# A ring of nine row buffers in place of eight for an expert gather, with a smaller descriptor reserve

## The edit

The ring gets a ninth buffer of 2048 floats per partition. [...] The number of rows that are chosen ahead of the others stays 8 and gets a name of its own. Counts that assumed that the ring divides the 256 gathers are worked out by buffer. One wait on a cleared tile (`zeroed`) is taken out with its signal.

```diff
@@ -121,7 +121,14 @@
 GROUPS = S // G
 ROUNDS = 2 * GROUPS
 GATHERS = ROUNDS * TOPK
-RING = 8
+RING = 9
+FIRST_ROWS = 8
+
+
+def uses(b, upto):
+    return len(range(b, upto, RING))
+
+
 BATCH = 2
 SLOTS = GATHERS // BATCH
 PER_GROUP = 2 * TOPK // BATCH
@@ -208,7 +215,7 @@
         hc_halo = sb("hc_halo", [P, 4, 2])
         dots = sb("dots", [P, 2, BATCH])
         gel = sb("gel", [P, 2, BATCH])
-        arena = sb("arena", [P, 34308])
+        arena = sb("arena", [P, 34308 + 2048])
         ps = ctx.enter_context(nc.psum_tensor("ps", [P, 8, 512], F32))
 
         def col(name, i=0, n=1):
@@ -240,6 +247,7 @@
 
 
         ring = [area(2048 * b, 2048) for b in range(6)] + [wring[:, 2, 4 * i:4 * i + 4, :].rearrange("p k n -> p (k n)") for i in range(2)]
+        ring.append(area(34308, 2048))
 
         def row(n):
 
@@ -428,7 +436,7 @@
                     sp.wait_ge(sem("chain_done"), 1)
                 elif (t, u) in ((2, "cv_g0"), (2, "cv_g1")):
                     for b in (6, 7) if u == "cv_g0" else (0, 1):
-                        sp.wait_ge(sem(f"row_free{b}"), GATHERS // RING)
+                        sp.wait_ge(sem(f"row_free{b}"), uses(b, GATHERS))
                 elif before and before[-1][1].startswith("cv_ab"):
                     sp.wait_ge(sem("pairs"), PAIR_NO[1, "gt7"] + 1)
                     if u in ("pl_v0", "pl_v1"):
@@ -479,7 +487,7 @@
                 b = n % RING
                 if n % TOPK == 0:
                     pool.wait_ge(sem("routed"), n // TOPK + (2 if n else 1))
-                elif n == RING:
+                elif n == FIRST_ROWS:
                     pool.wait_ge(sem("routed"), 2)
                 if n >= RING:
                     pool.wait_ge(sem(f"row_free{b}"), n // RING)
@@ -1141,7 +1149,8 @@
 
             def tokens_out(q):
 
-                act.wait_ge(sem(f"row_free{(2 * TOPK * (q + 1) - 1) % RING}"), 2 * TOPK * (q + 1) // RING)
+                n = 2 * TOPK * (q + 1) - 1
+                act.wait_ge(sem(f"row_free{n % RING}"), n // RING + 1)
                 if q >= 2:
                     aux_ready(act, f"back{q - 2}")
                 go(act.copy(ysb[q % 2], acc_ps(q)), "y_tok")
@@ -1393,7 +1402,6 @@
                 step()
                 tile_copy("Y64", Y, "Y_ready")
                 step()
-                need(act, "zeroed", t + 1)
                 tile_ready(act, f"intraT.{t}")
                 for n in (slice(0, CHUNK), slice(CHUNK, P)):
                     ins = act.copy(intraT[n, :, n], tile_chunks(f"intraT.{t}")[n])
@@ -1683,14 +1691,14 @@
                     done(V.tensor_tensor(gate[:, r * TOPK:(r + 1) * TOPK], gexp, gsum.broadcast_to([P, TOPK]), ALU.mult))
                 elif step == 15:
                     so_far()
-                    first = 0 if r else RING
+                    first = 0 if r else FIRST_ROWS
                     post(V.scalar_tensor_tensor(out=idx[:, r * TOPK + first:(r + 1) * TOPK], in0=picked[:, 0, first:], scalar=float(KEYS),
                                                 in1=picked[:, 1, first:], op0=ALU.mult, op1=ALU.add), "routed")
 
             def first_rows():
 
 
-                E = RING
+                E = FIRST_ROWS
                 halves = all_scores[:, 0:2 * KEYS].rearrange("p (s n) -> p s n", s=2)
                 hot8 = spare[:, 0:2 * E * E].rearrange("p (s j a) -> p s j a", s=2, j=E)
                 B2, B4 = [P, E, E], [P, 2, E, E]
@@ -2022,7 +2030,7 @@
                 next_power(2)
                 go(V.tensor_tensor(off32, Y, mask("off32"), ALU.mult))
                 go(V.memset(T_full, 0.0))
-                go(V.memset(intraT, 0.0), "zeroed")
+                go(V.memset(intraT, 0.0))
                 step()
                 tile_ready(dve, f"TT2.{t}")
                 gather_up("TT2", T_T, ALU.add, "TT_ready")
@@ -2461,7 +2469,7 @@
         "units": units, "grp": grp, "mod": mod,
         "uv": np.concatenate([a["expert_u"][0], a["expert_v"][0]], axis=1),
     }
-    nc = bacc.Bacc("TRN2", target_bir_lowering=False, num_devices=1)
+    nc = bacc.Bacc("TRN2", target_bir_lowering=False, num_devices=1, dynamic_dma_scratch_size=4096)
     args = [nc.dram_tensor(f"{n}_dram", v.shape, mybir.dt.from_np(v.dtype), kind="ExternalInput").ap() for n, v in arrays.items()]
     out = nc.dram_tensor("out", (P, KB, S), F32, kind="ExternalOutput").ap()
     build(nc, *args, out)
```

## The computation

```python
def peer_ffn(xn, w_query, sub_keys, expert_u, expert_v):
    bsz, seq, d = xn.shape
    q = (xn @ w_query).reshape(bsz, seq, PEER_HEADS, 2, PEER_HALF)
    scores = jnp.einsum("bshpd,hpnd->bshpn", q, sub_keys).astype(jnp.float32)
    s_top, i_top = lax.top_k(scores, PEER_TOPK)
    cand = (s_top[..., 0, :, None] + s_top[..., 1, None, :]).reshape(
        bsz, seq, PEER_HEADS, PEER_TOPK * PEER_TOPK)
    cand_idx = (i_top[..., 0, :, None] * PEER_KEYS + i_top[..., 1, None, :]).reshape(
        bsz, seq, PEER_HEADS, PEER_TOPK * PEER_TOPK)
    best, pos = lax.top_k(cand, PEER_TOPK)
    idx = jnp.take_along_axis(cand_idx, pos, axis=-1)
    gates = jax.nn.softmax(best, axis=-1).astype(xn.dtype)

    n_blk = (bsz * seq) // PEER_BLOCK
    sel = PEER_HEADS * PEER_TOPK
    xb = xn.reshape(n_blk, PEER_BLOCK, d)
    ib = idx.reshape(n_blk, PEER_BLOCK, sel)
    gb = gates.reshape(n_blk, PEER_BLOCK, sel)

    def block(args):
        xt, it, gt = args
        u = expert_u[it]
        v = expert_v[it]
        act = jax.nn.gelu(jnp.einsum("td,ted->te", xt, u), approximate=False)
        return jnp.einsum("te,ted->td", gt * act, v)

    y = lax.map(block, (xb, ib, gb))
    return y.reshape(bsz, seq, d)
```

## Baseline

| | |
|---|---|
| time, median of 3 runs | 1154.52 us (1153.68 to 1156.94) |
| profiled execution, its own time | 1155.37 us |
| its span | 1153.5 us |
| busy: PE, DVE, ACT, POOL | 917.8, 776.7, 366.2, 311.7 us |
| all transfers | 402.58 MB, mean 349 GB/s |
| software queue (gathers and one set of weights) | 40,320 packets, 293.62 MB |
| hardware queue (other weights) | 10,432 packets, 105.61 MB |
| gathers L490, first and last issue | 213.9 and 935.2 us |

### One profiled run, no edit

How to read it: one execution, slowest core, us unless ns; L and a number is a source line. 1 busy time by engine, 2 the same in 40 slices (tenths; PEclk the granted TensorE clock), 3 DMA queues, 4 the chain that set the end, 5 groups by cost and what they waited for, 6 DMA issues and landing times. The chain is left out here.

```text
span 1153.5 us, 20274 instructions
## 1 busy us (share of the span) xinstructions
PE 917.8 (80%) x8026; PEld 712.2 (62%) x8026; DVE 776.7 (67%) x2086; ACT 366.2 (32%) x918; POOL 311.7 (27%) x284
## 2 busy tenths in 40 slices
PE   6999999786887785777244447998887668999998
PEld 6998788775666573565111225786554314988887
DVE  5766746788898775855388978788786665953411
ACT  2511111236222232221011131686673108543100
POOL 0001000233343332423244545434544420000000
PEclk9999999899897898897555568998989568999999
DMA  9988796999999999999999999999999977343201
GB/s 356 420 358 329 256 386 249 424 420 424 393 421 422 420 424 421 420 423 422 424 422 420 417 419 421 414 404 420 420 403 419 422 324 287 143 173 110 74 1 37
DMA packets 51854, 402.58 MB, mean 349 GB/s; under 512 B 5808, under 2 KB 8368, under 8 KB 9392
## 3 DMA queue, kind: packets, MB, share of 16 engines
q0 software_dynamic: 40320, 293.62, 61.9%
q1 hardware_dynamic: 10432, 105.61, 22.5%
q10 hardware_dynamic: 1008, 2.06, 0.5%
HBM read 400.22 MB, written 1.05 MB: 348 GB/s over the span
## 5 line engine op out<-in xcount | busy, mean ns | idle before, releaser
L490 POOL DMA_INDIRECT arena<-uv_dram,arena x194 | 227.0, 1170 | 344.2 <-PE ps L696 274.4
L1807 DVE CUSTOM_DVE_ANT_0 arena<-arena 128x1024 f32<-128x1024 f32 x194 | 234.6, 1223 | 88.6 <-DMA arena<-uv_dram,arena 82.7
L696 PE MATMUL ps<-arena 128*32 128x256 f32 x1552 | 135.6, 479 | 157.1 <-DVE arena L1843 157.1
L696 PEld LDWEIGHTS ps<-arena 128*32 128x32 f32 x1552 | 47.6, 127 | 227.4 <-DVE arena L1843 191.1
L1248 ACT ACTIVATE gel<-dots 128x2 f32<-128x2 f32 x128 | 26.0, 203 | 403.2 <-DVE dots L1807 375.7
L544 PEld LDWEIGHTS ps<-xn,wring 128*128 128x128 f32 x896 | 109.4, 203 | 7.4 <-issue 6.1
L544 PE MATMUL ps<-xn,wring 128*128 128x128 f32 x896 | 112.7, 288 | 1.1 <-DMA wring<-units_dram 1.1
L1807 DVE CUSTOM_DVE_ANT_0 wring<-wring,arena 128x1024 f32<-128x1024 f32 x62 | 75.2, 1223 | 41.0 <-DMA wring<-uv_dram,arena 37.9
L490 POOL DMA_INDIRECT wring<-uv_dram,arena x62 | 71.7, 1156 | 111.7 <-PE ps L696 102.0
L1843 DVE TENSOR_SCALAR arena<-const,gel,arena 128x32 f32<-128x32 f32 x256 | 65.5, 308 | 25.2 <-ACT gel L1248 20.4
L696 PE MATMUL ps<-wring,arena 128*32 128x256 f32 x496 | 42.2, 468 | 48.8 <-DVE arena L1843 48.1
(11 more groups left out here) (329 smaller groups left out, 1524.6 us busy)
## 6 DMA issues: line engine op xcount, KB each, us to landing
wring<-units_dram SPq DMA_DIRECT2D x39, 2048.0 KB, 12.4
arena<-mod_dram POOLq DMA_DIRECT2D x24, 1024.0 KB, 9.0
arena<-units_dram SPq DMA_DIRECT2D x8, 2048.0 KB, 9.6
arena<-uv_dram,arena POOLq DMA_INDIRECT x194
wring<-units_dram SPq DMA_DIRECT2D x2, 1024.0 KB, 8.3
hA<-x_t_dram SPq DMA_DIRECT2D x2, 512.0 KB, 7.9
arena<-mem_t_dram SPq DMA_DIRECT2D x1, 1024.0 KB, 9.6
arena<-keys_dram ACTq DMA_DIRECT2D x2, 512.0 KB, 7.2
```

Source lines behind the costliest of these rows:

```text
L490: pool.indirect_dma_start(row(n), None, uv_d, bass.IndirectOffsetOnAxis(ap=idx[:, n:n + 1], axis=0)).then_inc(sem(f"row_in{b}"), 16)
L696: mm = pe.matmul(acc_ps(q)[G * c:G * (c + 1), :], lhsT=diag[:, s % 2, j, :], rhs=row(n)[:, D + 256 * c:D + 256 * (c + 1)], start=(p == 0 a ...
L1807: post(V.tensor_tensor_reduce(out=row(n)[:, 0:D], in0=row(n)[:, 0:D], in1=x_rep[q % 2], scale=1.0, scalar=0.0, op0=ALU.mult, op1=ALU.add, ...
```

## On the chip

Change in run time: +0.69%.

The kernel with nine buffers takes 1162.47 us (1161.55 to 1163.97, 5 runs) where the one before takes 1154.41 us beside it (1152.72 to 1156.94, 5 runs): a ratio of 1.0069, with an interval of 1.0057 to 1.0081. It is 8 us slower. The profiled execution took 1162.05 us, and its span is 1160.2 us, 6.7 us longer than the span before; the profiled execution of the kernel before, 1155.37 us, was itself 1.0 us above its median. A row, in what follows, is what one gather of 1 MB brings; the rows are numbered 0 to 255 in the order in which VectorE works them.

The account below looks back on a forecast made before the run. The prediction took DMA transfers to bound the gather stage; a gain of 1 to 3 us and a loss of 2 to 5 us summed to about +1.5 us, giving 1156 us, range 1150 to 1161.

Parts of the forecast that it names:

- What bounds the gather: Gather stage: transfers, not the ring, set the time; DMA share 1.01 at 422 GB/s, about 2.5 us per 1 MB row.
- The gain of 1 to 3 us: Gather stage: issuing gathers one row earlier wins back the shortfall of weak stretches, 1 to 3 us over the stage.
- The loss of 2 to 5 us: End of gathers: the first gate unit's early 2 MB load shares late DMA engines, landing the last row 2 to 5 us later.
- the case called strongest for slower: End of gathers: early weight load costs its full 5 us, deeper ring wins nothing: 1159.5 us; slower by over 0.3% had 0.35.
- The risk of the smaller reserve: Gather issue: the smaller descriptor reserve should not stop nine open gathers, though no row shows it; no size given.

## Looking back

### Why the prediction was wrong

**The main cause.** Renumbering the ring let the loads of two weight units, 2 MB each, start ahead of the last gathered rows (of 256, 1 MB each), and on the DMA engine that finished last (one engine by the reading of the packets below) those rows then took turns with the weights. Each load waits for the last rows in the two buffers that it overwrites. For the first load these are rows 249 and 250 with nine buffers, and were 254 and 255 with eight; for the second they are 252 and 253. With eight they were 248 and 249, but it stood behind the first in SyncE's order. With the ring at nine and both loads held until the last row was read, the kernel took 1154.31 us against 1154.58 before; with the first load alone free to go early 1159.88; as changed, with both early, 1162.47. The last row's dot product begins at 957.32 us in the changed kernel, at 951.06 in the old one and at 950.38 with both loads held. Moving one load ahead of the last rows in the old ring of eight did similar damage, 1158.73 us.

**What bounds the gather: right.** The prediction said that transfers and not the ring depth set the pace, and that is what the runs show. The DMA engines are busy in both kernels (422 GB/s at a share of 1.01 from 550 to 600 us), the ninth buffer sent most gathers out 1 to 8 us earlier, and half of the rows up to the last two were worked within 0.2 us of the old times. A row that was asked for earlier only waited longer in the queue: row 240's gather is issued at 894.21 us and its dot product begins at 911.77, 17.6 us later; before, it is issued at 899.31 and begins at 912.90, 13.6 us later.

**The gain of 1 to 3 us: wrong.** It was read off a stretch of 50 us that moved 406 GB/s where others moved 422. The changed kernel moved 420 in that stretch, as hoped, but no later row kept it: at 609 us the rows are 0.2 us ahead, at 821 us 0.1 us. A lead of about 1 us late in the stage shows up in the trace of the eight-buffer kernel with one early load too (0.9 us), so the ninth buffer did not make it. With the loads held the whole rest of the change measured 0 (0.999 to 1.0009 of the time before), which leaves room for at most about 1.2 us of gain.

**The loss of 2 to 5 us: the mechanism right, the size too small.** This is the step that failed. The prediction named the early load of the first gate unit and priced it at up to 5 us on the engines that finish late; that was good, with one load early the last row fell back by 4.9 to 5.0 us. But it counted one load. The second unit's load goes into buffers 0 and 1, which the new numbering ends at rows 252 and 253; it was issued at 948.93 us, ahead of the last row too, and took another 2.5 us (5.0 with one load early, 7.4 with both). With 7.4 for the loss and 0 for the gain the sum would have been about 1162 us, and the case called strongest for slower, 1159.5 us, still lay below what was measured.

**The risk of the smaller reserve: rightly left small.** With the smaller reserve, nine buffers and the loads held, nothing is lost (1154.31 us against 1154.58). The profile counts 40,320 packets for 280 transfers of GpSimd (256 gathers and 24 loads), 144 each: in the packet records 128 of 8 KB and 16 of 4 bytes, that is eight and one for each of the 16 engines if they share evenly. How large the reserve was before, and how much of it an open gather takes, no run shows; that nine would fit was the author's estimate.

**How the engines share.** With one load running the last two rows came 4.9 us apart, where rows came 2.5 us apart. The packet records of that run show the turns. They name no engine; that the single file after 946 us is that of one engine is a reading of it. On this engine, the one that finished last, a packet of a row, 8 KB in 0.31 us, alternated with a packet of the weights, 16 KB in 0.61 us, although the last gather had been issued at 932.79 us and the load at 941.69. The turns were equal, and the weights had two thirds of the time while they lasted. A load of 2 MB is 128 such packets, eight on each engine if they share evenly, and eight take 4.9 us. With both loads early, the eight packets of the last row had four of the first load and four of the second between them; the second load's other four came after the row, which is why it cost 2.5 us and not 4.9. So issuing the gather about 9 us earlier gave it no precedence here over a load from another engine's queue.

### What to carry to other kernels

When the DMA engines are busy throughout, as here, a deeper ring only moved waiting from the issuing engine into the queue (row 240 waited 17.6 us from its gather's issue, and 13.6 before); look at the share and the GB/s of the stage (1.01 and 422 from 550 to 600 us here), not at the issuer's waits. When buffers are renumbered, look up for each of them which item is now its last, and what was waiting for that: such a wait may have been keeping a bulky load out of the way of the last urgent transfers, and it should then be written as what it protects (the last row), not as what it happens to guard (a buffer). The first gate load went 12 us earlier here and its weights were used no sooner: their first use came 18.8 us behind the last row, and 18.4 us before the change.

### What was not expected of the hardware

Here the end of the saturated stage was not the end of all DMA engines at once. In the kernel before, the engines' mean share falls from 1.01 at 940 us and 0.80 at 942.5 to 0.15 at 945 and 0.09 at 947.5, while the last three rows still land about 2.5 us apart, as if at the full rate. The packet records of its trace read as a single engine at the end: each row has 16 packets of 4 bytes, one behind each part of it by this reading; 15 of the last row's have come by 946.4 us, and the last one comes at 950.6, after packets that follow one another in single file, eight of 0.31 us to a row. With both loads held it is the same (945.6 and 949.9 us): these are its windows (PEclk, DMA share, GB/s).

```profile
942.50:945.00 2.50, 1.00 0.68 275
945.00:947.50 2.50, 0.77 0.07 29
947.50:950.00 2.50, 0.50 0.08 29
```

VectorE began each of these rows only after its last part (the last one at 951.06 us, where the part was finished at 950.6), so one engine that was 4.2 us behind set the end for all, and 2 MB that looked like filling an idle time (mean share 0.15 and 0.09 in the kernel before, 0.07 and 0.08 with both loads held) took turns with exactly this one's packets. With the first load alone early, the 15 finished at 944.7 us and the last one at 954.4. Which engine it is the records don't say, nor why it is behind.
